# Cached keys and values laid out four rows to a partition, one transfer each

**Profile.** The page is one execution under the profiler, slowest core; times in us unless marked ns, Lnnn a source line. Parts: engine busy times, 40 slices in busy tenths (PEclk is TensorE's granted clock), DMA queues, the critical chain, the costliest instruction groups (busy, mean ns, idle before and its releaser), DMA issues.

```text
span 763.5 us, 16954 instructions; the slowest of 8 cores (757.5 to 763.5 us)
## 1 busy us (share of the span) xinstructions
PE 684.7 (90%) x5366; PEld 388.2 (51%) x5366; DVE 351.5 (46%) x984; ACT 377.6 (49%) x736; POOL 236.5 (31%) x609
## 2 busy tenths in 40 slices
PE   2879999898898898899999798887999999999897
PEld 1335554455565455556655465553444445666543
DVE  2476776244636264555645645453222233222323
ACT  3375675676657477667767566743222201333200
POOL 2064545514425142333512323343122201222200
PEclk9999999999999999999999999999999999999999
DMA  8847995885042250404401100009910067000057
GB/s 192 168 130 189 232 245 150 124 129 57 9 49 34 24 57 2 57 8 52 53 6 33 32 3 1 2 8 162 198 34 1 0 196 232 1 1 1 1 176 251
DMA packets 43414, 63.00 MB, mean 83 GB/s; under 512 B 19520, under 2 KB 25792, under 8 KB 42560
## 3 DMA queue, kind: packets, MB, share of 16 engines
q0 software_dynamic: 26592, 25.33, 24.6%
q1 hardware_dynamic: 16736, 36.60, 14.7%
HBM read 69.29 MB, written 17.83 MB: 114 GB/s over the span
## 4 chain that ended last, share of the span: by engine, by line
PE 71%; DVE 7%; issue 6%; DMA 6%; ACT 4%; POOL 4%; DVEq 0%; POOLq 0%; ACTq 0%; SPq 0%
PE psall L761 13%; PE psall L781 12%; PE psall L1034 8%; PE psall L1013 7%; PE psall L1019 7%; PE psall L884 6%; PE psall L1045 5%; PE psall L844 4%; PE psall L923 2%; DMA KVQ<-x_p 2%; DMA WB<-w_in 2%; ACT TMP L1141 2%; DMA WA<-w_in 2%; PE psall L826 1%; DVE TMP L1477 1%
## 5 line engine op out<-in xcount | busy, mean ns | idle before, releaser
L1141 ACT ACTIVATE TMP<-psall,consts 128x768 bf16<-128x768 f32 (+2 forms) x204 | 160.4, 830 | 54.2 <-PE psall L826 25.5
L781 PE MATMUL psall<-WA,XNT 128*128 128x512 bf16 (+1 forms) x408 | 97.0, 392 | 9.8 <-DVE XNT L1271 5.4
L761 PE MATMUL psall<-WB,XNT 128*128 128x512 bf16 (+1 forms) x408 | 99.7, 388 | 4.4 <-DVE WA L1427 1.5
L1526 DVE SCALAR_TENSOR_TENSOR TMP<-TMP,psall 128x512 f32<-128x512 f32 (+2 forms) x80 | 47.4, 594 | 117.1 <-PE psall L1034 61.5
L884 PE MATMUL psall<-KVQ,TMP 128*128 128x129 bf16 x1088 | 87.4, 223 | 14.6 <-DVE TMP L1477 13.1
L1736 POOL TENSOR_TENSOR KVQ<-TMP 128x512 bf16<-128x512 f32 (+2 forms) x40 | 43.1, 1078 | 152.9 <-DVE TMP L1526 152.9
L884 PEld LDWEIGHTS psall<-KVQ,TMP 128*128 128x128 bf16 x1088 | 67.3, 99 | 38.0 <-issue 32.9
L1211 ACT ACTIVATE TMP<-psall,consts 128x512 f32<-128x512 f32 (+2 forms) x40 | 24.6, 614 | 112.8 <-PE psall L1013 82.3
L781 PEld LDWEIGHTS psall<-WA,XNT 128*128 128x128 bf16 (+1 forms) x408 | 39.5, 101 | 57.2 <-issue 17.3
L1045 PE MATMUL psall<-WA,KVQ 128*128 128x512 bf16 (+1 forms) x272 | 60.8, 386 | 2.2 <-POOL KVQ L1736 2.0
L761 PEld LDWEIGHTS psall<-WB,XNT 128*128 128x128 bf16 (+1 forms) x408 | 38.4, 100 | 44.6 <-issue 9.8
(11 more groups left out here) (158 smaller groups left out, 1095.8 us busy)
## 6 DMA issues: line engine op xcount, KB each, us to landing
KVQ<-x_p SPq DMA_DIRECT2D x16, 512.0 KB, 5.2
OAB<-x_p SPq DMA_DIRECT2D x12, 512.0 KB, 8.9
y_p<-KVQ SPq DMA_DIRECT2D x24, 256.0 KB, 3.7
k_p<-TMP SPq DMA_DIRECT2D x16, 256.0 KB, 3.2
v_p<-TMP SPq DMA_DIRECT2D x16, 256.0 KB, 6.4
WB<-w_in POOLq DMA_DIRECT2D x16, 256.0 KB, 7.9
WA<-ck POOLq DMA_DIRECT2D x8, 512.0 KB, 7.3
WA<-cv POOLq DMA_DIRECT2D x32, 128.0 KB, 7.1
```

The source lines that it names most:

```text
L761: ins = e.matmul(banks[bk][0:nt, :], lhsT=XNT[:, kc_, c0:c0 + nt], rhs=Wt[:, kc_, :], start=(kc_ == 0), stop=(kc_ == 7))
L781: ins = e.matmul(banks[bk][0:nt, :], lhsT=XNT[:, c, c0:c0 + nt], rhs=Wt[:, c, :], start=(c == 0), stop=(c == 7))
L1141: ins = e.activation(out=p[:, 0:768].rearrange("p (c n) -> p c n", c=2)[:, :, c0:nq], in_=two[:, :, c0:nq], func=AF.Exp, bias=btab[:, col: ...
L1526: e.scalar_tensor_tensor(out=u[i][:, 0:n], in0=th[i][:, 0:n], scalar=1.0, in1=banks[4 * half + 2 + m][:, 0:n], op0=ALU.add, op1=ALU.mult). ...
```

**Starting point.**

| | us |
|---|---|
| median of 3 runs | 768.13 |
| the three runs | 764.6, 768.13, 862.87 |
| the profiled execution, its own time | 765.09 |
| its span on the slowest core (first to last instruction) | 763.5 |
| spans of the 8 cores | 757.5 to 763.5 |

**Computes.**

```python
def diff_attention(q, k, v, q_pos, k_pos, lam, slopes):
    s = jnp.einsum('bqhcd,bkhcd->bhcqk', q, k).astype(jnp.float32) * (DK_A ** -0.5)
    dist = jnp.abs(q_pos[:, None] - k_pos[None, :]).astype(jnp.float32)
    s = s - slopes[None, :, None, None, None] * dist[None, None, None]
    allowed = (k_pos[None, :] // CHUNK) <= (q_pos[:, None] // CHUNK)
    s = jnp.where(allowed[None, None, None], s, -jnp.inf)
    p = jax.nn.softmax(s, axis=-1)
    a = p[:, :, 0] - lam * p[:, :, 1]
    return jnp.einsum('bhqk,bkhe->bqhe', a.astype(v.dtype), v)
...
k_all = jnp.concatenate([cache_k_diff[l].astype(ka.dtype), ka], axis=1)
v_all = jnp.concatenate([cache_v_diff[l].astype(va.dtype), va], axis=1)
oa = diff_attn_step(qa, k_all, v_all, past, lam, slopes)
```

**Patch.** Partition p of a group now holds the four past frames 512 g + 4 p to 512 g + 4 p + 3, where it held 512 g + 128 j + p for j = 0 to 3. The four rows lie one after the other in memory, so the keys of a partition are one run of 8 KB where they were four runs of 2 KB. The values are still 16 runs of 512 bytes for each partition (each head goes to its own place beside the column of ones), but in one transfer instead of four. The table of biases is written for the new frames. Everything else, the buffers, the plan and the waits, is as before.

```diff
@@ -81,7 +81,7 @@
         for j in range(32):
             index[("sp", h, j)] = len(cols)
-            cols.append(SLOPES[h] * (128.0 * j + p - (PAST + 32.0)))
+            cols.append(SLOPES[h] * (512.0 * (j // 4) + 4.0 * p + j % 4 - (PAST + 32.0)))
@@ -1562,12 +1562,9 @@
         def load_cache(g):
-            src = ck.rearrange("(g b p) c -> g p b c", g=8, b=4)[g]
-            load(("kc", g), kc, src)
-            src = cv.rearrange("(g b p) (h e) -> g p b h e", g=8, b=4, h=4)[g]
-            for i in range(4):
-                key = ("vc", g) if i == 3 else ("vc_part", g, i)
-                e.dma_start(out=vc[:, i, :, 0:128], in_=src[:, i]).then_inc(up("ld_vc", *key, by=16), 16)
+            load(("kc", g), kc.rearrange("p b c -> p (b c)"), ck.rearrange("(g p b) c -> g p (b c)", g=8, b=4)[g])
+            src = cv.rearrange("(g p b) (h e) -> g p (b h) e", g=8, b=4, h=4)[g]
+            e.dma_start(out=vc.rearrange("p b h e -> p (b h) e")[:, :, 0:128], in_=src).then_inc(up("ld_vc", "vc", g, by=16), 16)
```

**After the run.** The kernel needs nearly the same time, 0.49% less.

| us | before | after |
|---|---|---|
| median, measured side by side (11 runs each) | 767.78 | 763.43 |
| lowest | 764.6 | 761.2 |
| the profiled execution, its own time | 765.09 | 761.3 |
| its span on the slowest core | 763.5 | 759.7 |

The ratio is 0.9951, with a 95% interval of 0.9934 to 0.9968: a gain of half a per cent. One of the eleven executions before took 862.87 us, in a slower state that some executions fall into whatever the kernel; the medians count such executions, the ratios and their intervals leave them out. The forecast was 760.9 us for an execution like the profiled one, which took 765.09 before and 761.3 now.

What follows compares the result with a forecast made beforehand. PE was taken to bound the kernel, busy 684.7 of 763.5 us. From 765.1 us, 3.4 of PE's waits behind POOL's load issues and 0.8 for the clock were subtracted, giving 760.9 us, range 756 to 769.

Steps and rivals of the forecast that it cites:

- The place of the gain: PE's transposes (L993) wait for gatings behind POOL's cache loads; four exposed waits, 5.1 us in sum.
- The issue of the values: On POOL, one transfer of 2048 runs per group: 1.7 us instead of 2.97.
- The issue of the keys: On POOL, one 8 KB run per partition: 0.55 us instead of 0.83 per group, as for w_oa.
- The exposed waits: PE's waits behind loads of groups 1, 3, 4, 5 shrink: 1.21 + 1.5 + 0.42 + 0.29 = 3.4 us.
- the sign of being right: In the new profile, waits of L993 for L1412 fall from 4.8 + 1.2 to about 2.6 us.
- The clock: Fall of PE's clock behind the 3.20 us wait, put at 1.6 us, may stay away; half counted, 0.8 us.
- Transfers: Cache landings get earlier or stay; nothing gained, as PE waits for none; tightest cover 2.5 us, group 0.
- Rival A: Values' issue goes by the run, 2.97 us, or the gain is lost: 764.0 or 765 us; chance 0.22.
- B: Values' issue nearly free of the runs: 2.5 us saved per load, 759.1 us; chance 0.12.
- D: Key transfer still cut at 2 KB, issue stays 0.83 us: 761.5 us; counted within the forecast's 0.60.
- C: One large values' issue holds POOL until its transfer drains, 7.1 us: 780.7, with the clock 785.5 us; chance 0.06.

Runs made afterwards that it cites:

- chain8: Changed kernel plus eight small POOL clears behind each load, each waiting for the one before; ratio 1.0029 to the kernel before, middle 391.8 us.
- keys_only: Changed kernel with the keys as changed but a group's values in four transfers again; ratio 0.9999 to the kernel before, middle 390.2 us.
- halves: Changed kernel with a group's values in two transfers instead of one; ratio 0.9938 to the kernel before, middle 388.1 us.
- pad6: Changed kernel plus 60 one-column POOL memsets behind each load, without waits between; ratio 0.9977 to the kernel before, middle 390.7 us.
- pad2: Changed kernel plus 20 one-column POOL memsets behind each load, without waits between; ratio 0.9943 to the kernel before, middle 387.5 us.
- again: Changed kernel timed once more, no edit; median 766.62 us against 767.11 before, ratio 0.999, middle 387.7 us.
- again2: Changed kernel timed another time, no edit; median 764.75 us against 768.09 before, ratio 0.9946, middle 387.8 us.
- chain24: Changed kernel plus 24 POOL clears behind each load, each waiting for the one before; ratio 1.0367 to the kernel before, middle 417.8 us.

**Why the prediction was right, and where it was not.**

The time, 760.9 us for the profiled execution, was met within 0.4 us (761.3). That it was met so closely is luck, in two ways. Two terms of the sum missed in opposite directions and cancel. And the executions of the changed kernel lie between 761.2 and 765.12, with the median at 763.43, where the prediction put it "about there too": the profiled one is the second lowest of eleven.

- **The place of the gain** held. Waits of L993 behind a load are what got shorter; chain8 puts POOL's time back and loses all of it, keys_only leaves the values' issues as four and has a middle of 390.2 us, between 391.9 and 387.8.
- **The issue of the values** was mis-sized: 1.7 us forecast, 1.17 measured. The step that failed is the slope of 0.50 to 0.73 ns a run, taken between 128 and 512 runs and carried to 2048. The values in the new layout take 0.78 us for 512 runs (keys_only), 0.91 for 1024 (halves) and 1.17 for 2048: 0.26, then 0.25 ns a run, so nearly a straight line, with half of my slope or less. The 0.74 of the old layout reads other rows of memory for the same 512 runs. The rule cited from the Trainium skill (DMA: Bandwidth & Descriptors, Anatomy of one DMA, SWDGE path), that many descriptors can be emitted before their extra cost shows, would have made it 0.74; what was measured, 1.17, lies between that and my 1.7.
- **The issue of the keys**: 0.55 forecast from w_oa, 0.615 measured, although w_oa has the same shape and still takes 0.55 in the changed kernel (it takes 0.63 in keys_only and halves):

```profile
L1555 POOL DMA_DIRECT2D WA<-w_oa x1 | 0.5, 547 | 0.0
```

  The 0.07 us matter to nothing; their cause is open.
- **The exposed waits**: 3.4 us forecast from a load shorter by 1.5. It is shorter by 2.0, and with that in place of 1.5 the same sum gives 1.21 + 2.0 + 0.42 + 0.29 = 3.9 us. The wait of 3.20 follows the load one for one on the cores where no fall of the clock began between 211 and 250. These are six of the eight cores before but only core 5 after; on the seven others the wait is 0.23 to 0.72 us. The load at group 3, from the first issue's start to the end of the last issue or clear, and the wait on such cores:

| kernel | load on POOL, us | wait of L993 near 250, us |
|---|---|---|
| before | 3.76 | 3.19 to 3.23 |
| chain8 | 3.71 | 3.25 |
| keys_only | 3.62 | 2.98 to 3.05 |
| pad6 | 3.57 | 2.84 to 2.91 |
| pad2 | 2.44 | 1.74 to 1.79 |
| halves | 2.42 | 1.75 to 1.76 |
| after, again, again2 | 1.79 | 1.09 to 1.21 |

  The wait is the load less 0.45 to 0.75 us over the whole table. Idle time of PE fell by 4.2 us and not 3.4, and the waits of L993 for L1412 came to 1.4 us on the slowest core, where 2.6 were named as the sign of being right.
- **The clock**: 0.8 us forecast, nothing measured. The fall behind the wait of 3.20 is gone, as said, but PE's busy time in the middle is the same (346.38 and 346.55; 344.8 and 344.7 in the mean of the cores), since the clock falls elsewhere: at 239, behind a wait of 2.3 us that was there before too and after which the clock stayed up, and at 489. The forecast named this ("or come elsewhere") and priced the term at half; it was worth nothing. What misled it is its core 2, read as a core on which the fall stays away. It had only come earlier. In the kernel before, cores 2 and 4 fell at 236 and not at 255, and the other six at 254 to 256, with no fall beginning between 211 and 250:

```profile
236.00:240.00 4.00, 3.73 (x14) 1.70 (x14) 1.18 (x5) 0.00 (x0) 2.96 (x6) 0.57 0.11 7
```

  This is core 2 before: granted clock 0.57 from 236 to 240, ahead of its wait of 1.42. In the changed kernel seven of the eight cores do the same, at 237 to 240. The fall at 239 comes ahead of the shortened wait, so the shortening did not bring it about; what did was not settled.
- **Transfers** held: landings play no part, as chain8 shows.
- **Rival A** (issue by the run) and **B** (nearly free) are excluded by the rows of the issue. B was not far off, though: 2.0 us saved lie midway between the forecast's 1.5 and B's 2.5. **D** as well: the keys' issue is 0.62, not 0.83. **C**: one issue of 2048 runs takes 1.17 us while its transfer takes 8.3, so POOL is not held by it. The Trainium skill (Perfetto Trace Analysis, DMA Instruction — SWDGE (GPSIMD)) says that the bar of such an instruction ends when its descriptors are generated, not when the data have moved; the trace agrees, by these two numbers. The price that I gave C, 780.7 to 785.5, was too low: chain24 shows 794 us already at 6.9 us a load, since I had counted four exposed places where six are, and 4.8 us for the clock where 11.2 were lost.

**What to carry to other kernels.**

When a helper engine issues transfers, price the issue as an instruction in that engine's queue, and look for what stands behind it that the critical engine waits for: here all of the gain is 2 us of POOL in front of a few inverse roots, and none is bandwidth. Fewer and larger issues pay when the issue is seen in such a wait, and two transfers instead of four already gave most of it. Where eight cores scatter by more than the effect, measure the stretch that the change touches, core by core, beside the total. Before taking another core as the picture of what a change will do, look at what had happened on that core ahead of the row.

**What was not expected of the hardware.**

- One POOL-issued transfer of 512-byte runs takes POOL 0.78 us for 512 runs, 0.91 for 1024 and 1.17 for 2048: about 0.25 ns a run on top of some 0.65 us, an estimate from these three. In the old layout 512 runs took 0.74.
- The bars of independent small clears overlap on POOL: 121 ns each, 30 ns apart in a row (60 in 1.79 us); with a wait between, 0.21 us apart (8 in 1.64 us).
- With the wait of 3.20 us cut, behind which the clock fell, PE's busy time did not get shorter: on seven of the eight cores the clock fell at 237 to 240, at a wait of 2.3 us that had been harmless on six of them.
- On eight cores that do the same work the projections end between 133.9 and 143.9 us in the profiled executions of these kernels, ahead of anything that was changed.
